# A mixture of experts walked two experts at a time, with full 128-row tiles

## The diff under test

Two experts, 128 rows, are one step, and 16 steps replace 32. The two column halves of the array now hold the two experts, so that the weight products keep their number and shape. The gather fills all 128 output rows at once, the scatter adds both experts in one product of 128 contracted rows, and the 32 sample tokens are gathered as two row groups and scattered as four column groups into a tile of their own (`ACC2`). The gate and up biases are four products of 32 contracted rows in four row groups; the down biases are put into the result tile `YB` before the first scatter, which adds them for every token at once. The gate and up product has four banks of PSUM in place of two, the activation goes in four chunks, and gather and down product share two banks. The weights' loads have an order of 12 chunks to a pair over seven buffers, each issued when a count of used weights is reached. The diff, cut to its core:

```diff
+        LAST_BANKS = ((6, 7), (2, 3), (0,))
+        BUFFERS = (4, 5, 0, 1, 2, "spare", 3)
+        CHUNK_AT = (0, 1, 2, 3, 4, 5, 6, 1, 2, 3, 4, 5)
...
-            def gate_up_biases(n, nb):
-                pe.wait_ge(sem("erow_ready"), n + 1)
-                for half in range(2):
-                    c = half * 1024 + nb * 512
-                    mm(PS[64 * half:64 * half + 64, nb, :], EROW[0:NE, :], BGU[0:NE, c:c + 512],
-                       start=True, stop=False, tile_position=(0, 64 * half))
-            pe.wait_ge(sem("expert_biases_loaded"), 32)
-            gate_up_biases(0, 0)
-            gate_up_biases(0, 1)
...
             def gather(n):
                 pe.wait_ge(sem("sel_ready"), n + 1)
-                for t in range(3):
-                    m = ROWS[t]
+                for t in range(2):
                     for half in range(2):
-                        last = mm(PS[64 * half:64 * half + 64, 2, :], SEL[0:m, t, :],
-                                  XN[0:m, t, half * 512:(half + 1) * 512], start=t == 0, stop=t == 2,
-                                  tile_position=(0, 64 * half))
+                        mm(PS[:, 4 + half, :], SEL[:, t].rearrange("p a s -> p (a s)"),
+                           XN[:, t, half * 512:(half + 1) * 512], start=t == 0, stop=False)
+                for half in range(2):
+                    r = slice(32 * half, 32 * half + 32)
+                    last = mm(PS[:, 4 + half, :], SEL[r, 2].rearrange("p a s -> p (a s)"),
+                              XN[r, 2, half * 512:(half + 1) * 512], start=False, stop=True,
+                              tile_position=(32 * half, 0))
                 last.then_inc(sem("gathered"), 1)
             def turn_gathered(n):
-                pe.wait_ge(sem("xg_kept"), n + 1)
+                pe.wait_ge(sem("xg_kept"), 2 * n + 2)
+                for half in range(2):
+                    for c in range(4):
+                        k = 4 * half + c
+                        last = nc.tensor.transpose(PS[:, 4 + half, c * P:(c + 1) * P], XG[:, k * P:(k + 1) * P], ident)
+                    last.then_inc(sem("xg_turned"), 1)
+            def scatter(q, t, banks=(6, 7)):
+                if banks == (6, 7):
+                    pe.wait_ge(sem("scatter_added"), 3 * q + t + 1)
+                if t < 2:
+                    for half in range(2):
+                        last = mm(PS[:, banks[half], :], SW[:, t * P:(t + 1) * P], YB[:, half * 512:(half + 1) * 512],
+                                  start=True, stop=True)
+                else:
+                    for c in range(4):
+                        last = mm(PS[32 * c:32 * c + 32, banks[0], 0:256], SW[:, SEQ:NTOK], YB[:, c * 256:(c + 1) * 256],
+                                  start=True, stop=True, tile_position=(0, 32 * c))
+                last.then_inc(sem("scattered"), 1)
+            def turn_acts(it, c):
+                pe.wait_ge(sem("act_ready"), 4 * it + c + 1)
+                if c >= 2:
+                    pe.wait_ge(sem("at_ready"), 4 * it + c - 1)
+                for t in range(2):
+                    last = nc.tensor.transpose(PS[:, 6 + c % 2, t * P:(t + 1) * P], AC[:, c, t * P:(t + 1) * P], ident)
+                last.then_inc(sem("act_turned"), 1)
+            def down(it, c):
+                if c % 2 == 0:
+                    for a in range(2):
+                        chunk_loaded(it, 8 + c + a)
+                pe.wait_ge(sem("at_ready"), 4 * it + c + 1)
+                for t in range(2):
+                    for half in range(2):
+                        for a in range(2):
+                            w = weights(8 + c // 2 * 2 + a, 4, D)
+                            last = mm(PS[64 * a:64 * a + 64, 4 + half, :], AT[:, 2 * c + t, 64 * a:64 * a + 64],
+                                      w[:, 2 * (c % 2) + t, half * 512:(half + 1) * 512],
+                                      start=c == 0 and t == 0, stop=c == 3 and t == 1, tile_position=(0, 64 * a))
+                if c % 2 == 1:
+                    last.then_inc(sem("weights_used"), 1)
+            def expert_pair(it, q):
+                pe.wait_ge(sem("erow_ready"), it + 1)
+                pe.wait_ge(sem("gu_kept"), 4 * it + 1)
                 for c in range(4):
-                    last = nc.tensor.transpose(PS[:, 2, c * P:(c + 1) * P], XG[:, c * P:(c + 1) * P], ident)
-                last.then_inc(sem("xg_turned"), 1)
...
-            def expert(it, q, pair, odd):
-                pe.wait_ge(sem("xt_ready"), q + 1)
+                    r = slice(32 * c, 32 * c + 32)
+                    mm(PS[:, c, :], EROW[r].rearrange("p a s -> p (a s)"), BGU[r, :], start=True, stop=False,
+                       tile_position=(32 * c, 0))
+                pe.wait_ge(sem("xt_ready"), 2 * q + 2)
                 for k in range(KT):
                     j = k // 2
-                    if k == 0 and odd:
-                        pe.wait_ge(sem("spare_loaded"), 16 + pair * 16)
-                    elif k == 0:
-                        pe.wait_ge(sem("slot0_loaded"), 16 * slot_loads(front, 0) + 16 + pair * 16)
-                    elif k % 2 == 0:
-                        pe.wait_ge(sem(f"slot{j}_loaded"), 16 * slot_loads(front, j) + 16 + it * 16)
-                    w = SPARE if j == 0 and odd else slot(j, 2, 2 * FF)
-                    for nb, half in halves:
-                        c = half * 1024 + nb * 512
-                        last = mm(PS[64 * half:64 * half + 64, nb, :], XT[:, k, :], w[:, k % 2, c:c + 512],
-                                  start=False, stop=k == KT - 1, tile_position=(0, 64 * half))
-                    if k % 2 == 1 and k < KT - 1:
-                        last.then_inc(sem("expert_units_used"), 1)
+                    if k % 2 == 0:
+                        for a in range(2):
+                            chunk_loaded(it, 2 * j + a)
+                    for c in range(4):
+                        for a in range(2):
+                            w = weights(2 * j + a, 2, 2 * FF)
+                            last = mm(PS[64 * a:64 * a + 64, c, :], XT[:, k, 64 * a:64 * a + 64],
+                                      w[:, k % 2, c * 512:(c + 1) * 512],
+                                      start=False, stop=k == KT - 1, tile_position=(0, 64 * a))
+                    if k % 2 == 1:
+                        last.then_inc(sem("weights_used"), 1)
                     if k == 1:
                         pe.wait_ge(sem("y_rows_ready"), it + 1)
                         pe.wait_ge(sem("sw_ready"), it + 1)
-                        for half in range(2):
-                            mm(PS[64 * half:64 * half + 64, 5, :], EROW[0:NE, :],
-                               BD[0:NE, half * 512:(half + 1) * 512],
-                               start=True, stop=False, tile_position=(0, 64 * half))
-                        scatter(3 * q, 0)
+                        scatter(q, 0)
                     elif k == 3:
-                        scatter(3 * q + 1, 1)
+                        scatter(q, 1)
                     elif k == 5:
-                        scatter(3 * q + 2, 2)
-                last.then_inc(sem("gate_up_ready"), 1)
-                gather(q + 1)
-                pe.wait_ge(sem("expert_steps"), 3 * it + 1)
-                gate_up_biases(it + 1, 0)
-                pe.wait_ge(sem("act_ready"), it + 2)
-                for c in range(4):
-                    last = nc.tensor.transpose(PS[:, 4, c * P:(c + 1) * P], AC[:, c * P:(c + 1) * P], ident)
-                last.then_inc(sem("act_turned"), 1)
-                gate_up_biases(it + 1, 1)
-                pe.wait_ge(sem("at_ready"), it + 1)
-                for k in range(KT):
-                    j = 4 + k // 4
-                    if k % 4 == 0:
-                        pe.wait_ge(sem(f"slot{j}_loaded"), 16 * slot_loads(front, j) + 16 + it * 16)
-                    w = slot(j, 4, D)
-                    for half in range(2):
-                        last = mm(PS[64 * half:64 * half + 64, 5, :], AT[:, k % 4, 64 * (k // 4):64 * (k // 4) + 64],
-                                  w[:, k % 4, half * 512:(half + 1) * 512],
-                                  start=False, stop=k == KT - 1, tile_position=(0, 64 * half))
-                    if k == 3:
-                        last.then_inc(sem("expert_units_used"), 1)
+                        scatter(q, 2)
                         pe.wait_ge(sem("selw_ready"), it + 1)
                         for t in range(3):
                             n = ROWS[t]
-                            turned = nc.tensor.transpose(PS[:, 3, COL0[t]:COL0[t] + n],
+                            turned = nc.tensor.transpose(PS[:, 7, COL0[t]:COL0[t] + n],
                                                          SELW[0:n, t].rearrange("p a s -> p (a s)"), ident[0:n, 0:n])
                         turned.then_inc(sem("sw_turned"), 1)
-                        turn_gathered(q + 1)
-                last.then_inc(sem("down_ready"), 1)
```

(274 more changed lines are left out.)

86 lines of the change are left out of this document (41 added, 45 removed).

## The computation

```python
def expert_block(args):
    xe, e = args
    gu = xe @ w_gate_up[e] + b_gate_up[e]
    g = jnp.minimum(gu[:, 0::2], SWIGLU_LIMIT)
    u = jnp.clip(gu[:, 1::2], -SWIGLU_LIMIT, SWIGLU_LIMIT)
    act = (u + 1.0) * (g * jax.nn.sigmoid(SWIGLU_ALPHA * g))
    return act @ w_down[e] + b_down[e]
...
yb = lax.map(expert_block, (xb, block_e))
out = jnp.zeros((n_tok, d), jnp.float32).at[row_tok].add(yb.reshape(n_rows, d) * row_w[:, None])
```

## Where the time went without the edit

| what | value |
|---|---|
| time, median of 3 runs | 1507.58 us (1504.48 to 1508.64) |
| span of the profiled execution | 1499.6 us |
| TensorE busy | 1416.6 us, 94% |
| VectorE, ScalarE busy | 414.1 us, 279.0 us |
| chain that ended last | PE 90%, DVE 5%, ACT 4% |
| expert weights: loads of 2048 KB | 112 + 64 + 16 |
| first and last start of a gate and up product with weights | 460.7 us, 1476.2 us |

### One profiled run, no edit

One profiled execution on the slowest core, in us unless ns is written; L12 is line 12 of the kernel. 1 busy time (PEld: TensorE's weight loads), 2 busy tenths in 40 slices (PEclk: granted clock), 3 DMA queues, 4 the chain that ended last, 5 costly groups with the idle time before them and its releaser, 6 DMA issues.

```text
span 1499.6 us, 16322 instructions
## 1 busy us (share of the span) xinstructions
PE 1416.6 (94%) x6562; PEld 542.2 (36%) x6562; DVE 414.1 (28%) x663; ACT 279.0 (19%) x519; POOL 34.2 (2%) x42
## 2 busy tenths in 40 slices
PE   7997788997788999999999999999999999999998
PEld 3476444344442333333333333333333333333332
DVE  1347720134042222223222222222222222222223
ACT  2135233113321111111111111111111111111110
POOL 0012400000000000000000000000000000000000
PEclk9998778998987999999999999999999999999999
DMA  9151078742183999999999999999999999999992
GB/s 346 72 194 39 1 259 338 255 174 90 56 336 143 368 382 394 377 394 397 399 389 385 400 399 401 391 387 397 397 401 400 381 395 390 382 395 384 382 390 85
DMA packets 95533, 470.19 MB, mean 314 GB/s; under 512 B 6401, under 2 KB 6657, under 8 KB 60660
## 3 DMA queue, kind: packets, MB, share of 16 engines
q1 hardware_dynamic: 93812, 463.69, 78.8%
q0 software_dynamic: 1696, 6.14, 1.3%
HBM read 463.94 MB, written 5.88 MB: 313 GB/s over the span
## 4 chain that ended last, share of the span: by engine, by line
PE 90%; DVE 5%; ACT 4%; issue 1%; DMA 0%; SPq 0%; DVEq 0%; ACTq 0%
PE PS L907 30%; PE PS L943 16%; PE PS L887 7%; PE PS L869 6%; PE PS L837 4%; PE PS L363 4%; PE PS L663 3%; PE PS L390 2%; PE PS L917 2%; PE PS L705 2%; PE PS L878 1%; PE PS L623 1%; PE PS L932 1%; PE PS L952 1%; PE PS L717 1%; ACT arena L1681 1%
## 5 line engine op out<-in xcount | busy, mean ns | idle before, releaser
L907 PE MATMUL PS<-ring,arena 128*64 128x512 f32 x1792 | 410.7, 600 | 0.8 <-ACT arena L1779 0.8
L1463 DVE TENSOR_TENSOR X<-X,PS 128x1024 f32<-128x1024 f32 (+1 forms) x99 | 120.3, 1217 | 695.9 <-PE PS L887 695.9
L943 PE MATMUL PS<-ring,arena 128*64 128x512 f32 x1024 | 241.6, 615 | 0.0
L907 PEld LDWEIGHTS PS<-ring,arena 128*64 128x64 f32 x1792 | 120.6, 137 | 276.1 <-issue 276.1
L1791 ACT ACTIVATE arena<-arena 128x512 f32<-128x512 f32 x32 | 20.1, 629 | 553.9 <-DVE arena L1484 553.9
L943 PEld LDWEIGHTS PS<-ring,arena 128*64 128x64 f32 x1024 | 69.7, 140 | 147.4 <-issue 120.9
L887 PE MATMUL PS<-arena 64*128 64x512 f32 x396 | 111.2, 640 | 0.9 <-ACT arena L1799 0.9
L869 PE MATMUL PS<-arena 128*64 128x512 f32 (+1 forms) x396 | 98.1, 613 | 2.9 <-issue 2.9
L837 PE MATMUL PS<-arena 32*64 32x512 f32 x264 | 71.3, 618 | 0.0
L887 PEld LDWEIGHTS PS<-arena 64*128 64x128 f32 x396 | 30.0, 184 | 80.6 <-issue 80.6
L907 PE MATMUL PS<-arena 128*64 128x512 f32 x256 | 57.6, 592 | 0.0
(11 more groups left out here) (323 smaller groups left out, 1083.4 us busy)
## 6 DMA issues: line engine op xcount, KB each, us to landing
ring<-in_w_gate_up SPq DMA_DIRECT2D x112, 2048.0 KB, 11.8
ring<-in_w_down SPq DMA_DIRECT2D x64, 2048.0 KB, 10.0
arena<-in_w_gate_up SPq DMA_DIRECT2D x16, 2048.0 KB, 15.0
ring<-in_w_in SPq DMA_DIRECT2D x6, 2048.0 KB, 17.2
ring<-in_cache_win_k SPq DMA_DIRECT2D x8, 1024.0 KB, 7.1
ring<-in_cache_win_v SPq DMA_DIRECT2D x8, 1024.0 KB, 10.8
ring<-in_w_out SPq DMA_DIRECT2D x2, 2048.0 KB, 13.8
ring<-in_cache_mem_k SPq DMA_DIRECT2D x4, 1024.0 KB, 7.7
```

The lines of the kernel that those rows point to most:

```text
L907: last = mm(PS[64 * half:64 * half + 64, nb, :], XT[:, k, :], w[:, k % 2, c:c + 512], start=False, stop=k == KT - 1, tile_position=(0, 64 ...
L943: last = mm(PS[64 * half:64 * half + 64, 5, :], AT[:, k % 4, 64 * (k // 4):64 * (k // 4) + 64], w[:, k % 4, half * 512:(half + 1) * 512], ...
L1463: v.tensor_tensor(x, x, PS[0:n, b:b + 2, :], ALU.add).then_inc(sem("scatter_added"), 1)
```

## On the chip

New time over old: 0.9566, so faster.

The kernel after the change takes 1442.72 us, median of 4 runs (1441.12 to 1444.06), against 1506.87 us before (1504.48 to 1508.64): a ratio of 0.9566, 95% interval 0.9546 to 0.9586.

A forecast was written before the change was run, and what follows sets the result against it. DMA was to bound the experts' stage at 63 to 63.6 us a pair. Gains of 11 to 21 us there, plus an end of 18 us for 30, less some 5 us idle DMA, made about 30: 1478 us, range 1462 to 1496.

The forecast's parts named there:

- TensorE set the pace before: Experts' stage, old kernel: TensorE, busy 300.00 of 300 us, sets 64.3 us a pair by a little; loads wait for its buffers.
- The sizes of what is removed: TensorE's work per pair: biases 4.2 to 0.9 us, down biases 2.2 to 0, scatter 6.8 to 3.9, gather less 1 to 2.
- The loads become the limit: Experts' stage after the change: TensorE needs 58 us a pair, weight loads 63 to 63.6, so TensorE waits for weights.
- The limit of the loads was 63 to 63.6 us a pair, from 396 to 400 GB/s: Weight loads in the experts' stage: 12 of 2 MB, 25.2 MB a pair, at 396 to 400 GB/s take 63 to 63.6 us.
- What a pair gains: Experts' stage: about 1 us a pair, 11 to 21 us in all.
- The gain at the end: Kernel's end: after the last load, about 18 us of down products, scatter and store, where TensorE worked on for 30 before.
- TensorE's clock could fall with the new waits, and the kernel end slower: Experts' stage: at mean granted clock 0.87, 58 us become 66 a pair, kernel about 1535 us; chance of slower 0.06.

## Afterwards

### Why the prediction was too small by half

The main cause of the 64 us: the change takes work off TensorE, which set the pace with 64.3 us for two experts, until the weights' loads set it at 60.0 us. Sixteen pairs make 69.5 us from the first weight product to the last (1029.5 us before, 960.0 after). In the two profiled executions, which differ by 60.4 us, some 7 us are given back by a later start, 460.7 us before and 467.5 after, and 2 us in a longer end after the last down product (9.3 us before, 11.7 after). No run shows why the stage starts later.

- **TensorE set the pace before: right.** With the gate, up and down bias products alone left out of the old kernel, 3.2 us an expert, it took 1434.44 us, as fast as the whole change and a little faster. With two more gathers a pair put into the new kernel it took 1585.72 us.
- **The sizes of what is removed: nearly right.** Forecast for a pair: biases 4.2 to 0.9 us, down biases 2.2 to 0, scatter 6.8 to 3.9, gather less by 1 to 2. The groups of the new trace give 1.1 for the biases, 0 for the down biases, 4.6 for the scatter and 4.7 for the gather (5.9 before), together 8.7 us less in place of some 10. TensorE was forecast at 58 us a pair with its wait for the activation; with half of the down weights not loaded the new kernel ran at 58.1.
- **The loads become the limit: right.** Without a quarter of the gate and up products the new kernel gained 9 us of 1443, the rate stayed at 418 GB/s, and TensorE's waits for weights grew from 1.1 to 5.5 us a pair.
- **The limit of the loads was 63 to 63.6 us a pair, from 396 to 400 GB/s: wrong, and this is the step that failed.** It is 60.0 to 60.2 us (25.17 MB at 418 GB/s). The prediction took a DMA busy share of 1.00 beside 396 GB/s for engines at their limit, though it also said that TensorE sets the pace and the loads wait for its buffers: 25.17 MB in the 64.3 us of a pair are 391 GB/s, what TensorE asked for and not what the loads could give. TensorE let loads go in bursts, at the pace at which buffers came free, and between the bursts the rate fell, as slices of 3.15 us of the old trace show: 289 to 356 GB/s beside 419 to 436, all at a busy share of 0.8 or more. In the holes the trace's issue and landing times show stretches with a single load on its way; in the old kernel without bias products there were always two or more, and no holes. That too few loads on their way make the holes is argued from this; that the same loads in the same order run at 418 GB/s once TensorE has less to do is shown by the kernel without bias products. What a pair gains was forecast as about 1 us and is 4.3 us; over 16 pairs that is 11 to 21 us in all by the forecast, against 69.
- **The gain at the end: partly right.** It was forecast that the last load would be followed by 18 us in place of 30. It was 22 us (the loads stop at about 1417 us of 1439.2). The later start of the stage, 6.8 us, was not in the sum. With 418 GB/s in it, the sum of the prediction would have been 4.1 x 16 + 12 - 5 = 73 us, less the later start 66, and with the end as measured 62; measured, 64.
- **TensorE's clock could fall with the new waits, and the kernel end slower: it fell a little and cost nothing.** The granted clock is 0.98 to 0.99 in the stage with TensorE 94% busy, where it was 0.99 to 1.00 before. In eight short stretches between 560 and 1400 us it stood at the lower of its two levels (0.50, 1.2 GHz); one of them made a group of products 5.35 us long that takes 3.65 at the full clock, so they cost about 1 us a pair, an estimate, in time that the loads left free. Where a quarter of the gate and up products was left out and TensorE was 86 to 87% busy, it was 0.94 to 0.95, which cost nothing there either, because the loads set the pace.

The trace had the right figure, to 2%, in its finer slices: the rate outside the holes, 419 to 436 GB/s, where 418 was then held. The Trainium skill, "DMA: Bandwidth & Descriptors", section "Bandwidth", gives 425 GB/s for 16 MB moved by one core with the other of its pair idle (issued from GpSimd, where these loads are issued by SyncE), and 435 GB/s as the ceiling of the ports, by which 396 GB/s would not have been a limit; the measured 418 GB/s agrees with it. The same page of the Trainium skill names about 358 GB/s as what binds loads from HBM, which it also gives as the share of a core when both cores of a domain stream; with one core at work, no long stretch in the middle of this stage, before or after, was so slow.

What the runs do not divide: of the 64 us, which part of the change earned it. Leaving out the bias products alone already brought two experts to 60.1 us, about what the loads need, so the full-tile gather and scatter and the pairing found little left to gain. Of the 8.7 us a pair that TensorE lost in work, 4.3 became time. Another 2.3 show again as waits for the activation, and the last 2 (58.1 against 60.0) lie below the loads' limit, as 1.1 us of waits for weights and, by the estimate above, about 1 us at the lower clock.

### What to carry to other kernels

Take the limit of a transfer from the fine slices in which its queue is surely full, not from the average of a stretch in which another engine sets the pace, however high the busy share: an average at 1.00 hid 5%. When two resources are both near full, find the second one's real limit first, since it fixes what any saving on the first is worth. And try the cheapest saving alone: here leaving out the bias products gave as much as the whole rebuilding. That kernel lacks the biases, which are needed; whether their cheaper form alone, which takes 5.3 us off a pair (4.2 to 1.1 and 2.2 to 0), would reach the loads' limit was not run. Without the biases 6.4 us less work gave 4.4 (64.3 to 59.9), since TensorE then waited for the activation; by that measure 5.3 would give 3 to 4 us of the 4.3, an estimate.

### What was not expected of the hardware

- A high DMA busy share does not mean a high rate. In a hole of the kernel before, the engines were busy at a share of 0.98 and moved 313 GB/s; 11 us earlier they were busy at 1.01 and moved 424 (us from:to, length, busy time of each engine, granted clock, DMA share, GB/s):

```profile
910.40:913.55 3.15, 3.15 (x18) 1.10 (x16) 0.00 (x0) 1.25 (x2) 0.00 (x0) 1.00 0.98 313
891.00:899.00 8.00, 8.00 (x38) 2.46 (x36) 2.20 (x3) 0.00 (x0) 0.00 (x0) 1.00 1.01 424
```

- The rate of 418 GB/s came out the same in three kernels with two orders of loads, with about 2.9 loads in flight (old order without bias products: six loads of 2 MB an expert, 12.5 to 17 us each from issue to landing, in 30 us) or 3.6 (new order: twelve in 60 us, 17 to 21 us each). With about 2.1 (before: 10 to 15 us each in 32 us) it averaged 392.
- A short fall of TensorE's clock looks like a wait. In the new kernel the first 16 down product instructions of a pair show 5.35 us of unbroken work, and 3.65 us in the kernel that loads half of the down weights. The 1.7 us are no wait for a load: by the trace's landing times the weights that these products read had landed at 859.3 and 864.4 us, before the products began at 870.3. The granted clock makes the difference. It was 0.68 over the 5.35 us, and 0.50 (1.2 GHz) in the middle of them, against 1.00 over the 3.65 us. Before both groups TensorE had stood idle for 1.38 and 0.96 us, waiting for the activation; why the clock fell in one and not in the other no run shows. First the kernel after, then the kernel with half the down loads, each with the group in order of time and the stretch with its granted clock (third number from the end):

```profile
870.29 5.35 PE L920 MATMUL PS<-ring,arena 128*64 128x512 f32 x16
870.29:875.64 5.35, 5.35 (x18) 1.76 (x18) 2.86 (x7) 0.69 (x2) 0.00 (x0) 0.68 1.04 424
872.00:874.00 2.00, 2.00 (x8) 0.76 (x6) 1.22 (x3) 0.00 (x0) 0.00 (x0) 0.50 1.05 432
```

```profile
857.20 3.65 PE L920 MATMUL PS<-ring,arena 128*64 128x512 f32 x16
857.20:860.85 3.65, 3.65 (x18) 1.28 (x18) 2.86 (x7) 0.69 (x2) 0.00 (x0) 1.00 0.81 343
```
